# Input projection by Strassen applied twice: sums taken from PSUM, split tokens kept in DRAM, and one product's second use added by accumulating DMAs

### What is the reference?

```python
h = rms_norm(x, mix_norm_w[l])                 # (2048, 1024)
z = h @ w_in[l]                                # w_in: (1024, 7424)
sq, sk, sv, rq, rk, rv, rg, mq, zg = split_cols(z, IN_SIZES)
...                                            # three mixers, merge, w_out
h2 = rms_norm(x, ffn_norm_w[l])
x = x + routed_experts(h2, w_router[l], b_router[l], w_up[l], b_up[l], w_down[l], b_down[l])
```

### Which lines change?

Tiles `a`, `unit` and `b` (four blocks each) take the place of `a`, `b` and five rotating units. The first inner result of a block is added by VectorE, straight from PSUM, to what an earlier outer product left, so no combination is left for GpSimd; ScalarE takes results only in P1 and P5. P5 is kept alone in `unit`. Its uses in the output blocks of P7 and P3 are made by DMAs issued by GpSimd that add `unit` to `z` in DRAM, after P7's and P3's sums have been stored there. The split tokens (`pairs`, high and low, 1 MB a round) of the 49 rounds of the first quarter are stored in `a_split` and loaded in the other three, four rounds ahead into five buffers, instead of being made again; so ScalarE's rounding and VectorE's subtraction of tokens, the loads of `a` and the token sums S1 to S4 are done in the first quarter alone. The token sums there are all GpSimd's.

```diff
     @staticmethod
-    def by_scalar(j):
-        return j in (Q1, Q6, Q5, Q4)
+    def by_scalar(n):
+        o, j = divmod(n, PRODUCTS)
+        return o % PRODUCTS in (P1, P5) and j in (Q1, Q6, Q5, Q4)
...
+    SPLITS = PRODUCTS * PRODUCTS
+    OF = (C11, C11, C12, C22, C22, C12, C21)
...
+        def held(o, x):
+            return (inputs.a, inputs.unit, inputs.a, inputs.b, inputs.unit, inputs.a, inputs.b)[o % PRODUCTS][x]
+        def before(o, x):
+            return (None, inputs.a, inputs.a, inputs.a, None, inputs.a, inputs.b)[o % PRODUCTS][x]
...
         def _(sp):
+            def store_pair(n):
+                sp.wait_ge(a_hi_made.sem, n + 1)
+                sp.wait_ge(a_lo_made.sem, n + 1)
+                sp.dma_start(io["a_split"][n], inputs.pairs[n % PAIRS][:].bitcast(F32)).then_inc(pair_out[n % PAIRS].sem, 16)
+            def load_pair(n):
+                m = n - SPLITS
+                i = Steps.pair(n)
+                if m >= LATER_PAIRS:
+                    sp.wait_ge(summed.sem, summed.after(n - LATER_PAIRS, H))
...
+                m %= SPLITS
+                sp.wait_ge(pair_out[m % PAIRS].sem, 16 * (m // PAIRS + 1))
+                sp.dma_start(inputs.pairs[i][:].bitcast(F32), io["a_split"][m]).then_inc(pair_in[i].sem, 16)
...
+            for n in range(ROUNDS):
...
+                if n < SPLITS:
+                    store_pair(n)
...
+                elif n >= SPLITS and n + 4 < ROUNDS:
+                    load_pair(n + 4)
...
         def _(act):
-                wait_stationary(act, o, j)
-                act.copy(inputs.a_hi[n % 2][:], stationary(o, j)).then_inc(a_hi_made.sem, 1)
+                if n < SPLITS:
+                    wait_stationary(act, o, j)
+                    if n >= PAIRS:
+                        act.wait_ge(pair_out[n % PAIRS].sem, 16 * (n // PAIRS))
+                    act.copy(inputs.pairs[n % PAIRS][:, 0, :], stationary(o, j)).then_inc(a_hi_made.sem, 1)
...
         def _(dve):
-                dve.wait_ge(a_hi_made.sem, n + 1)
-                dve.tensor_tensor(inputs.a_lo[n % 2][:], stationary(o, j), inputs.a_hi[n % 2][:].bitcast(F32),
-                                  ALU.subtract).then_inc(a_lo_made.sem, 1)
+                if n < SPLITS:
+                    dve.wait_ge(a_hi_made.sem, n + 1)
+                    dve.tensor_tensor(inputs.pairs[n % PAIRS][:, 1, :], stationary(o, j),
+                                      inputs.pairs[n % PAIRS][:, 0, :].bitcast(F32), ALU.subtract).then_inc(a_lo_made.sem, 1)
...
                 dve.wait_ge(summed.sem, summed.after(n, h + 1))
-                dve.wait_ge(taken_act.sem, Steps.taken(Steps.product(o, (None, Q1, None, None, Q5, Q6)[j]), True))
-                held = half(unit(o, x), h)
-                dve.tensor_tensor(held, held, sums(n, h), ALU.add).then_inc(taken_dve.sem, 1)
+                to = half(held(o, x), h)
+                dve.tensor_tensor(to, half(before(o, x), h) if opens else to, sums(n, h), ALU.add).then_inc(taken_dve.sem, 1)
...
         def _(pool):
-            def combine(o, x):
...
+            def add_to_z(g, outer, x):
...
+                if outer == P7:
+                    pool.wait_ge(memory.b_out[x].sem, 16 * (2 * g + 1))
                 else:
+                    pool.wait_ge(memory.a_out[x].sem, 16 * (g + 1))
+                pool.dma_start(block_of_z(g * PRODUCTS + outer, x), inputs.unit[x][:], accum_op=ALU.add).then_inc(
+                    memory.added[x].sem, 16)
...
+            for o in range(PRODUCTS):
+                combine_s(o, S4)
+                if o + 1 < PRODUCTS:
+                    combine_s(o + 1, S3)
+                    combine_s(o + 1, S1)
                     combine_s(o + 1, S2)
+            for g in range(GROUPS):
+                for outer in (P7, P3):
+                    for x in (C11, C22, C12, C21):
+                        add_to_z(g, outer, x)
...
         def _(pe):
                 pe.wait_ge(w_lo_made.sem, n + 1)
-                pe.wait_ge(a_lo_made.sem, n + 1)
+                if n < SPLITS:
+                    pe.wait_ge(a_lo_made.sem, n + 1)
+                else:
+                    pe.wait_ge(pair_in[i].sem, 16 * ((n - SPLITS) // LATER_PAIRS + 1))
```

More of the change, by code:

```diff
@@ L137 @@
 SUB = QUADS * 2 * P
-HELD_UNITS = 5
+PAIRS = 3
+LATER_PAIRS = 5
 OUTER = PRODUCTS * GROUPS
@@ L160, in by_scalar, with second, first, pair @@
     @staticmethod
-    def by_scalar(j):
-        return j in (Q1, Q6, Q5, Q4)
+    def by_scalar(n):
+        o, j = divmod(n, PRODUCTS)
+        return o % PRODUCTS in (P1, P5) and j in (Q1, Q6, Q5, Q4)
     @staticmethod
     def taken(n, scalar):
-        o, j = divmod(n, PRODUCTS)
-        per = 4 if scalar else 3
-        return 2 * (o * per + sum(1 for i in range(j + 1) if Steps.by_scalar(i) == scalar))
+        whole, rest = divmod(n + 1, PRODUCTS * PRODUCTS)
+        every = sum(1 for i in range(PRODUCTS * PRODUCTS) if Steps.by_scalar(i) == scalar)
+        return 2 * (whole * every + sum(1 for i in range(rest) if Steps.by_scalar(i) == scalar))
     @staticmethod
-    def combined(o):
-        g, outer = divmod(o, PRODUCTS)
-        return PRODUCTS * g + (0, 1, 2, 3, 5, 6, 7)[outer]
+    def second(x):
+        return (Q2, Q3, Q7, Q4)[x]
     @staticmethod
-    def stores(o):
-        return o % PRODUCTS in (P2, P5, P3, P4)
+    def first(x):
+        return (Q1, Q6, Q5, Q4)[x]
     @staticmethod
[L182 to L200, removed]
+    def pair(n):
+        if n < PRODUCTS * PRODUCTS:
+            return n % PAIRS
+        return (1, 2, 3, 4, 0)[(n - PRODUCTS * PRODUCTS) % LATER_PAIRS]
 class Memory:
@@ L211, in __init__ @@
         self.loaded = Signal(sems, nc, "m_loaded", 32)
-        self.z_out = [Signal(sems, nc, f"p_z_out{u}", 16) for u in range(HELD_UNITS)]
+        self.unit_out, self.a_out, self.b_out, self.added = ([Signal(sems, nc, f"p_{n}_out{x}", 16) for x in range(4)]
+                                                             for n in ("unit", "a", "b", "added"))
     def load(self, sp, io):
@@ L216, in load @@
         sp.dma_start(self.w[:, 0, :], io["mem_norm_w"].to_broadcast([P, D])).then_inc(self.loaded.sem, 16)
-    def wait_sent(self, eng, k):
-        eng.wait_ge(self.z_out[Steps.place(k)].sem, 16 * Steps.sent(k))
     def wait_upper_written(self, eng):
         for x in range(4):
-            self.wait_sent(eng, Steps.held(OUTER - 2, x))
+            eng.wait_ge(self.unit_out[x].sem, 16 * GROUPS)
+            eng.wait_ge(self.added[x].sem, 16 * 2 * GROUPS)
     def wait_written(self, eng):
-        for k in range(Steps.held(OUTER - 1, 3) + 1 - HELD_UNITS, Steps.held(OUTER - 1, 3) + 1):
-            self.wait_sent(eng, k)
+        for x in range(4):
+            eng.wait_ge(self.b_out[x].sem, 16 * 2 * GROUPS)
 class Inputs:
@@ L247, in __init__ @@
         early, _ = zip(*(place(f"w{n}", [HALF_K, 2 * G]) for n in "ad"))
-        self.unit, unit_at = zip(*(place(f"unit{u}", [QUADS, G]) for u in range(HELD_UNITS)))
+        self.unit, unit_at = zip(*(place(f"unit{u}", [QUADS, G]) for u in range(4)))
         late, late_at = zip(*(place(f"w{n}", [HALF_K, 2 * G]) for n in "cb"))
@@ L255, in __init__ @@
         self.mixed, _ = zip(*(place(f"t{i}", [2, G]) for i in range(3)))
-        self.a_hi, a_hi_at = zip(*(place(f"ahi{i}", [SUB], F32R) for i in range(2)))
-        self.a_lo, _ = zip(*(place(f"alo{i}", [SUB], F32R) for i in range(2)))
-        self.sub, _ = place("sub", [5, SUB])
+        pairs, pair_at = zip(*(place(f"pair{i}", [2, SUB], F32R) for i in range(PAIRS)))
+        self.sub, sub_at = place("sub", [5, SUB])
+        self.pairs = pairs + tuple(nc.alloc_sbuf_tensor_at(f"p_pair{i}", [P, 2, SUB], F32R, offset=sub_at + (i - PAIRS) * 2 * SUB * 4)
+                                   for i in range(PAIRS, LATER_PAIRS))
         self.m_ss, _ = place("m_ss", [8])
@@ L263, in __init__ @@
         self.stacks_at = (hi_at[0], a_at[0], unit_at[-1] + CHAIN * 4 - row, b_at[0])
[L264 removed]
+        assert hi_at[0] + row <= pair_at[0]
         self.x_at, self.x_room = late_at[0], 2 * TALL * 4
[L266 to L268 removed]
+        self.h_at = pair_at[0]
+        self.extra_at = pair_at[2]
+        assert unit_at[0] <= self.stacks_at[2]
         self.w_in = [Signal(sems, nc, f"p_w_in{n}", 16) for n in "adcb"]
@@ L491, in project_inputs @@
         taken_act, taken_dve = Signal(io["sems"], nc, "p_taken_act"), Signal(io["sems"], nc, "p_taken_dve")
-        combined = [Signal(io["sems"], nc, f"p_combined{x}") for x in range(4)]
+        pair_in = [Signal(io["sems"], nc, f"p_pair_in{i}", 16) for i in range(LATER_PAIRS)]
+        pair_out = [Signal(io["sems"], nc, f"p_pair_out{i}", 16) for i in range(PAIRS)]
         outer_made = Signal(io["sems"], nc, "p_outer_made", 16)
@@ L557, in wait_moving, with wait_stored @@
                 eng.wait_ge(t_made[(None, None, T2, T1, T3, None, T4)[j]].sem, o + 1)
[L559 to L565, removed]
-            g, outer = divmod(o, PRODUCTS)
```

(171 more changed lines are left out.)

42 lines of the change are left out of this document (6 added, 36 removed).

### What does the profiler show before the change?

The page is one execution under the profiler, slowest core; times in us unless marked ns, Lnnn a source line. Parts: engine busy times, 40 slices in busy tenths (PEclk is TensorE's granted clock), DMA queues, the critical chain, the costliest instruction groups (busy, mean ns, idle before and its releaser), DMA issues. The chain is left out here.

```text
span 4961.6 us, 94607 instructions
## 1 busy us (share of the span) xinstructions
PE 4515.1 (91%) x28462; PEld 4126.1 (83%) x28463; DVE 3637.3 (73%) x5643; ACT 2498.3 (50%) x4567; POOL 1239.8 (25%) x696
## 2 busy tenths in 40 slices
PE   5778778768778999999999999999999999999998
PEld 4667667657666887887889999999999999999998
DVE  7999999999996996344567777777666666656564
ACT  4334434334335884222236667666655555555554
POOL 3554554563553330001221001111011010111100
PEclk7889989889889999999999999999999999999999
DMA  7223233233134544435447777776676665756565
GB/s 269 74 96 138 73 115 122 71 118 125 62 108 177 190 171 183 149 131 178 141 146 217 218 224 224 223 215 203 205 206 186 203 206 180 209 175 204 176 189 139
DMA packets 573894, 823.40 MB, mean 166 GB/s; under 512 B 52928, under 2 KB 498880, under 8 KB 567680
## 3 DMA queue, kind: packets, MB, share of 16 engines
q1 hardware_dynamic: 548976, 743.18, 45.4%
q0 software_dynamic: 24720, 77.67, 6.9%
HBM read 663.61 MB, written 157.09 MB: 165 GB/s over the span
## 5 line engine op out<-in xcount | busy, mean ns | idle before, releaser
L3075 DVE TENSOR_TENSOR e_wlo<-e_raw,e_whi 128x512 fp32r<-128x512 f32 x1548 | 1046.4, 687 | 389.7 <-ACT e_whi L2942 366.9
L2942 ACT CAST e_whi<-e_raw 128x512 fp32r<-128x512 f32 x1548 | 949.0, 649 | 25.3 <-issue 10.8
L919 PE MATMUL p_acc<-p_hi,p_ahi 128*128 128x464 f32 x1568 | 633.4, 404 | 354.1 <-issue 338.3
L919 PEld LDWEIGHTS p_acc<-p_hi,p_ahi 128*128 128x128 f32 x1568 | 321.1, 205 | 433.0 <-issue 393.8
L3233 PE MATMUL e_acc<-e_x_both,e_whi 128*128 128x264 f32 (+6 forms) x2176 | 640.7, 294 | 0.0
L3235 PE MATMUL e_acc<-e_x_both,e_whi 128*128 128x264 f32 (+6 forms) x2176 | 637.8, 293 | 0.0
L3234 PE MATMUL e_acc<-e_x_both,e_wlo 128*128 128x264 f32 (+6 forms) x2176 | 637.7, 293 | 0.0
L920 PE MATMUL p_acc<-p_lo,p_ahi 128*128 128x464 f32 x1568 | 621.6, 396 | 0.0
L921 PE MATMUL p_acc<-p_hi,p_alo 128*128 128x464 f32 x1568 | 618.6, 394 | 0.0
L3233 PE MATMUL e_acc<-e_ahi,e_whi 128*128 128x264 f32 (+11 forms) x2048 | 594.1, 290 | 0.4 <-DVE e_alo L3120 0.4
L3235 PE MATMUL e_acc<-e_alo,e_whi 128*128 128x264 f32 (+11 forms) x2048 | 584.3, 285 | 0.0
(11 more groups left out here) (418 smaller groups left out, 9709.3 us busy)
## 6 DMA issues: line engine op xcount, KB each, us to landing
e_raw<-in_w_up SPq DMA_DIRECT2D x1036, 256.0 KB
e_raw<-in_w_down SPq DMA_DIRECT2D x512, 256.0 KB
z<-p_unit SPq DMA_DIRECT2D x64, 928.0 KB, 4.0
p_sub<-a SPq DMA_DIRECT2D x108, 512.0 KB, 3.7
b_gates<-z SPq DMA_DIRECT2D x16, 1536.0 KB
oT<-x_oT SPq DMA_DIRECT2D x16, 1024.0 KB, 9.6
b_raw<-oT SPq DMA_DIRECT2D x15, 1024.0 KB
x_z<-z SPq DMA_DIRECT2D x16, 896.0 KB
```

The lines of the kernel that those rows point to most:

```text
L919: pe.matmul(out, a_hi[:, at], hi[:, k, :], start=opens and k == 0, stop=False, skip_group_check=chained)
L2942: act.copy(held(w_hi, u), loaded(u)).then_inc(hi_made.sem, 1)
L3075: dve.tensor_tensor(held(w_lo, u), loaded(u), held(w_hi, u).bitcast(F32), ALU.subtract).then_inc(lo_made.sem, 1)
```

### What were the times without the change?

| | |
|---|---|
| time, median of 3 | 4966.23 us |
| profiled execution, its own time | 4963.81 us |
| its span | 4961.6 us |
| mean granted clock of TensorE | 0.959 of full |
| PE (TensorE) busy | 4515.1 us, 91% |
| DVE (VectorE) busy | 3637.3 us, 73% |
| ACT (ScalarE) busy | 2498.3 us, 50% |
| POOL (GpSimd) busy | 1239.8 us, 25% |
| moved by DMA | 823.40 MB |

### What was expected?

VectorE was taken to bound the input projection; 38 us off the first quarter and 100 off each of three others make 338, 4966 - 338 = 4628 us, predicted as 4630, range 4560 to 4740.

### What happened to the run time?

New time over old: 0.9303, so faster.

The kernel takes 4619.07 us after the change (median of four, 4617.5 to 4623.16), against 4965.89 us before: a ratio of 0.9303, 95% interval 0.9287 to 0.9319, 347 us less. All of it lies in the projection: its last matmul of line one starts at 1169.6 us instead of 1514.7, 345 us earlier, and what follows takes as long as before.

The account below looks back on a forecast made before the run.

Parts of the forecast that it names:

- Two things fill VectorE: Input projection: VectorE subtracts for both operands of every product, and GpSimd's sums hold it up, 5.12 us against 1.22 without.
- The last three quarters have 175 operations of 1.11 us on VectorE: Projection, quarters two to four: VectorE needs 194 us, so TensorE with 247 us would become the bound.
- The DMAs move about 90 MB a quarter at 340 GB/s: Projection, last three quarters: the DMAs need 262 us, so each quarter takes 262 us instead of 362.
- the DMA sum: Last three quarters: about 90 MB at some 340 GB/s gives 262 us, beside TensorE's 247 us.
- The first quarter takes 325 us: Projection, first quarter: token splits, GpSimd's sums and 51 MB of stores remain; DMAs need 315 us; 325 us instead of 363.
- VectorE's 300 us: Projection, first quarter: VectorE needs 254 us undisturbed, some 300 with GpSimd's 28 sums.
- Accumulating blocks costs their bytes and their reading: Projection's DMAs: 8 MB of accumulated blocks a quarter, also read; if far costlier and quarters take 300 us, 4742 us.
- The way to the other side: Projection: DMAs so costly that a quarter takes 365 us, the first 400: about 5010 us; chance of slower 0.03.

### Why the prediction came true, and where its sizes were off

The prediction was 4630 us, from a sum that takes 338 us off the time before; 4619 us were measured, 347 less, all in the projection.

The main cause: before, VectorE bounded each quarter of the projection (it was busy 337 of 360 us), and 132 us of its 337 were time in which GpSimd's sums held up operations with two operands in SBUF. The 132 are worked out as what those operations took over the four quarters above their undisturbed 1.11 and 1.22 us, 528 us, divided by four; without them VectorE would have needed about 205 us, less than TensorE's 247. With VectorE relieved, TensorE's idle time in the projection fell from 340 to 85 us, and the granted clock rose from 0.89 to 0.96, which took another 95 us off its busy time. That the held operations alone were enough is shown by the kernel before with only GpSimd's sums of whole blocks left out: for as many operations VectorE was busy 240 us a quarter instead of 337, and the projection ended at 1131.9 us instead of 1514.7, 383 us earlier, more than the 345 us of the whole change. That kernel leaves out sums that the result needs. The change has to make them all the same: VectorE makes 82 sums from PSUM a quarter where it made 42, some 41 us more, and DMAs add the rest. The Trainium skill's page "SBUF — State Buffer", section "Who interferes with whom", says that a VectorE instruction with two SBUF inputs contends with a GpSimd instruction that reads SBUF, that one with at most one SBUF input does not, outside the two-port modes, and that the lock on the shared port pair is exclusive. The trace agrees: a subtraction took 5.12 us beside a pair of GpSimd sums, ending 1.1 us after the pair, and 1.22 us alone, and the sums from PSUM kept their 1.11 us in both kernels.

Step by step:

- Two things fill VectorE, splitting the operands and being held up by GpSimd's sums. Right, but the two are no halves of the gain. Leaving only the token work of the last three quarters out of the kernel before ended the projection 274 us earlier; leaving only the block sums out ended it 383 us earlier. Each brought VectorE under TensorE's 247 us a quarter (218 and 240 us) and the quarter to 270 and 263 us, and little more can be gained below that. In the finished kernel the split kept in DRAM is worth 35 us (4653.67 us with the tokens split again in every quarter), and useless sums put back on GpSimd in the last three quarters cost 24 us (4642.79 us), 20 of them in the projection.
- The last three quarters have 175 operations of 1.11 us on VectorE, 194 us, so TensorE becomes the bound. Right: VectorE was busy 184 to 187 us, as operations of 1.11 us start 1.03 us apart, and TensorE 249 to 252. (The clock of 0.90 that the prediction reads beside TensorE's 276 us before is the mean of that stretch; it rose to 0.98 in the last two quarters.)
- The DMAs move about 90 MB a quarter at 340 GB/s, so a quarter takes 262 us. The quarters took 278.5, 261 and 260 us, 14 us more in all. The profile counts 82 MB in the third (315 GB/s for 261 us); its count does not hold the 8 MB that are read again for adding, so the bytes were right. The way in which DMAs set the time was another than a rate that fills the quarter: in mid-quarter their share fell to 0.54 with TensorE never waiting; where weights, stores and adding DMAs meet at the end of a quarter TensorE ran on at first, but at the start of the third and of the fourth quarter TensorE waited 12.2 us, for one pair of split tokens, and then ran its first matmuls 0.39 us apart instead of 0.21. That wait is nearly all of what those quarters took above 247 us, and that it came to the 15 us of the DMA sum is in part luck. The second quarter was the worst: TensorE waited 23 us in five waits at its start, 7.2 of them for weights that landed late. Its first loads stand behind the stores of the last split tokens; that these stores are the reason is not shown.
- The first quarter takes 325 us. It took 301.5: this is the term that was off most. VectorE's 300 us were 265: its own 254 were some 236, as operations start closer together than they last, and 77 us of GpSimd held it some 30 us and not 46. The DMAs moved 92 MB by the profile's count, which leaves out what is read for adding, where the forecast had 100 without that. No engine was full: TensorE was busy 264 us, and what makes up the other 38 is not separated.
- Accumulating blocks costs their bytes and their reading. Right in size for the DMAs: 16 MB a quarter at 340 GB/s are 47 us, and 7.6 MB at the measured 5.5 us a MB are 42. With these 32 DMAs left out the projection ended 66 us earlier, and with plain writes in their place 43 us earlier. Without them the third quarter took 247.13 us, TensorE's own time.
- The way to the other side, DMAs so full that the first quarter takes 400 us and the others 365, did not come: they took 301.5 and at most 278.5.

The two errors, 24 us too much for the first quarter and 14 too little for the other three, partly cancelled: the sum had been 4628 us, and 10 us less is 4618. That the forecast came within 11 us is in this part luck.

### What carries over to other kernels?

Before counting an engine's instructions, compare the mean of one operation with its shortest: where VectorE's operations with both operands in SBUF take twice their time beside GpSimd, moving GpSimd's work to sums that read PSUM can be worth more than removing work. When two parts of a change relieve the same engine, their gains do not add: each is capped where the next engine's time begins, here 247 us a quarter, and either part alone gave most. A transfer that is affordable on average can still stall the engine where other transfers bunch: here TensorE ran on through some 80 us of full DMAs and then waited 12. So look at the DMA share in short stretches and at what is queued ahead of the load that is needed next.

### What did the runs show of the hardware that was not expected?

- GpSimd's sums do not slow all of VectorE. Sums of 128x928 with one operand in PSUM took 1110 ns beside 190 us of GpSimd a quarter; subtractions of the same size with both operands in SBUF took 2268 ns on average. The stretch per us of GpSimd was 0.69 in the kernel before (132 of 190 us) and 0.36 in the kernel after with useless sums put back (41 of 114 us), where about half of VectorE's operations read PSUM; VectorE was also idle more and the sums shorter there, so PSUM is not shown to be the whole reason.
- An adding DMA took the DMA engines more than twice the time of a plain one. Over two quarters, 540 us together, GpSimd's queue took 19.3% for 19.09 MB in 10607 packets with adding, 5.5 us a MB, and 8.3% for 17.73 MB in 3590 packets without, 2.5 us a MB; a block of 928 KB landed after 19.4 us instead of 9.9.
